# Hybrid mLSTM/gMLP layer with experts: router loads on another queue, tables in four strips, later bias rows

**Profile.** The page is one execution under the profiler, slowest core; times in us unless marked ns, Lnnn a source line. Parts: engine busy times, 40 slices in busy tenths (PEclk is TensorE's granted clock), DMA queues, the critical chain, the costliest instruction groups (busy, mean ns, idle before and its releaser), DMA issues.

```text
span 1298.9 us, 28681 instructions
## 1 busy us (share of the span) xinstructions
PE 1131.2 (87%) x11031; PEld 519.3 (40%) x11032; DVE 496.7 (38%) x1245; ACT 201.7 (16%) x293; POOL 217.6 (17%) x384
## 2 busy tenths in 40 slices
PE   8999999989989998989989898989797989797750
PEld 4445554534434443434444333434343434343320
DVE  1393453564423432423343332323233323232317
ACT  2104321111111111111111111111111111111101
POOL 1000112001212221212221111212121212121112
PEclk9999999989979999989999999999899999999995
DMA  9308307668999999999999999999999999999997
GB/s 352 119 33 280 109 1 300 242 234 341 419 422 405 412 425 427 425 426 427 424 426 426 423 425 425 424 425 424 422 426 426 424 427 422 422 426 424 425 419 278
DMA packets 67945, 472.84 MB, mean 364 GB/s; under 512 B 9072, under 2 KB 27052, under 8 KB 42704
## 3 DMA queue, kind: packets, MB, share of 16 engines
q1 hardware_dynamic: 57928, 447.29, 83.4%
q0 software_dynamic: 7776, 20.46, 4.1%
q10 hardware_dynamic: 2216, 4.75, 1.0%
HBM read 447.43 MB, written 25.04 MB: 364 GB/s over the span
## 4 chain that ended last, share of the span: by engine, by line
DMA 58%; PE 30%; SPq 6%; DVE 3%; issue 3%; ACT 0%; POOL 0%; POOLq 0%; DVEq 0%; ACTq 0%
DMA W<-in_w_up_dram 55%; PE B L1271 11%; PE B L1569 8%; PE B L1423 3%; PE B L1586 3%; PE B L1302 2%; SPq L314 2%; SPq L319 1%; SPq L397 1%; DMA W<-in_b_router_dram 1%; SPq L399 1%; DMA hres<-misc,idx_s 1%; DVE W L1233 1%; DMA W<-in_w_in_dram 0%; DVE W L1234 0%
## 5 line engine op out<-in xcount | busy, mean ns | idle before, releaser
L1569 PE MATMUL B<-W,misc 128*32 128x512 f32 x4992 | 593.4, 622 | 114.7 <-DMA W<-in_w_up_dram 90.4
L1569 PEld LDWEIGHTS B<-W,misc 128*32 128x32 f32 x4992 | 186.0, 113 | 469.9 <-issue 463.8
L1586 PE MATMUL B<-W,misc 128*32 128x256 f32 x4992 | 286.8, 380 | 1.1 <-DVE misc L1178 0.9
L1586 PEld LDWEIGHTS B<-W,misc 128*32 128x32 f32 x4992 | 191.3, 111 | 119.0 <-issue 50.0
L1158 DVE TENSOR_TENSOR misc<-B,misc 128x512 f32<-128x512 f32 x78 | 54.0, 692 | 409.0 <-PE B L1569 408.3
L696 ACT ACTIVATE misc<-misc 128x256 f32<-128x256 f32 x78 | 32.5, 416 | 821.1 <-DVE misc L1162 821.1
L1271 PE MATMUL B<-W 128*128 128x512 f32 x320 | 140.2, 593 | 0.0
L513 POOL COPY idx_g<-idx_tab 128x1 uint32 (+1 forms) x77 | 14.3, 185 | 583.3 <-DVE misc L1192 559.2
L696 ACT ACT_TABLE_LOAD x78 | 100.1, 1283 | 9.3 <-DVE idx_tab L1141 7.9
L525 POOL DMA_INDIRECT yrow<-misc,idx_s x75 | 75.1, 1002 | 135.0 <-DVE misc L1180 135.0
L1271 PEld LDWEIGHTS B<-W 128*128 128x128 f32 x320 | 59.6, 190 | 69.1 <-issue 69.1
(11 more groups left out here) (294 smaller groups left out, 514.9 us busy)
## 6 DMA issues: line engine op xcount, KB each, us to landing
W<-in_w_up_dram SPq DMA_DIRECT2D x128, 2048.0 KB, 13.3
W<-in_w_down_dram SPq DMA_DIRECT2D x64, 2048.0 KB, 9.8
W<-in_w_in_dram SPq DMA_DIRECT2D x5, 2048.0 KB, 19.8
yrow<-W SPq DMA_DIRECT2D x1, 8192.0 KB, 40.9
W<-yrow SPq DMA_DIRECT2D x4, 2048.0 KB, 19.9
W<-in_x_dram SPq DMA_DIRECT2D x8, 512.0 KB, 6.8
W<-in_w_out_dram SPq DMA_DIRECT2D x1, 4096.0 KB, 15.7
W<-in_w_in_dram SPq DMA_DIRECT2D x2, 1024.0 KB, 7.0
```

The costliest lines, as they stand in the source:

```text
L1569: ins = mm(B[0][BT * j:BT * (j + 1), :].rearrange("p (g h c) -> p g h c", g=2, h=2), xT[:, BT * k:BT * (k + 1)], up(par)[:, k, :, :, P * j ...
L1586: ins = mm(B[5][BT * j:BT * (j + 1), 0:QC], aT[:, BT * q:BT * (q + 1)], down(par)[:, q, QC * j:QC * (j + 1)], start=(q == 0), stop=(q == N ...
```

**Timings so far.**

| | us |
|---|---|
| median of 3 executions | 1299.21 (1298.92 to 1302.57) |
| the profiled execution | 1301.6 |
| its span | 1298.9 |
| TensorE busy with matmuls | 1131.2 (87%) |
| VectorE busy | 496.7 (38%) |
| ScalarE busy | 201.7 (16%) |
| GpSimd busy | 217.6 (17%) |

**Task.**

```python
def reference(x, ...):
    xn = rms_norm(h, norm1_gain)
    h = h + hybrid_mixer(xn, ...)          # projection, mLSTM heads, spatial gating, w_out
    hn = rms_norm(h, norm2_gain)
    h = h + moe_ffn(hn, w_router, b_router, w_up, b_up, w_down, b_down)
    return rms_norm(h, final_gain)

def moe_ffn(x, ...):                        # 512 tokens, D = 1024, top 4 of 32 experts
    logits = x @ w_router + b_router
    top_logit, top_idx = lax.top_k(logits, 4)
    gate = jax.nn.softmax(top_logit, axis=-1)
    # the 2048 (token, expert) pairs are sorted by expert and padded to blocks
    hb = xb @ w_up[e] + b_up[e]             # 1024 -> 2048
    act = h_glu * sigmoid(1.702 * h_glu) * (h_lin + 1.0)    # after clamping at 7
    y  = (act @ w_down[e] + b_down[e]) * g  # 1024 -> 1024, added to the token's row
```

**Change tried.** Four loads (two broadcast halves of the second norm's gain, the router's weights, the router's bias) move from SyncE's queue to ScalarE's, to the same point of the data flow, with the router's weights first. TensorE waits for them at the first `router_strips` and no longer at the first `router_turn`. The 16 matmuls of a table write four column strips in turn, each a sum of four, and the matrix that spreads the table (now 128 rows, from `fold32`) adds the four sums; the copies in between take 128 partitions instead of 32. In the expert loop the up bias row is asked for before piece 3 instead of before piece 1, and the down bias row after piece 5 instead of before piece 4.

```diff
@@ shapes
-        tok_s, gate_s = r(48).bitcast(f16)[0:BT, :], r(96)[0:BT, :]
+        tok_s, gate_s = r(48).bitcast(f16), r(96)
@@ SyncE, first part
             sp.wait_ge(s_hgr, NT)
-            for n in range(2):
-                sp.dma_start(n2row[n], norm2_gain[:, 512 * n:512 * (n + 1)].broadcast_to([P, 512])).then_inc(s_n2row, 16)
-            sp.dma_start(wr, w_router[0].rearrange("(k p) n -> p k n", p=P)).then_inc(s_n2row, 16)
-            sp.dma_start(rb, b_router.broadcast_to([P, NE])).then_inc(s_n2row, 16)
             first(1, 1)
@@ SyncE, expert loop
                     for n in range(6):
                         sp.wait_ge((*m_u, m_yh, m_y)[n], done)
                         sp.nop(nofuse=True)
-                        if n == 1:
+                        if n == 3:
                             sp.wait_ge(m_z, done)
                             sp.nop(nofuse=True)
                             load_bias_up(sp, par, e)
-                        if n == 4:
-                            sp.wait_ge(m_ys, done)
-                            sp.nop(nofuse=True)
-                            load_bias_dn(sp, par, e)
                         if n >= AHEAD:
                             sp.wait_ge(s_w[par][n - AHEAD], 16 * i + 16)
                         load_piece(sp, par, n, e)
+                    sp.wait_ge(m_ys, done)
+                    sp.nop(nofuse=True)
+                    load_bias_dn(sp, par, e)
@@ ScalarE, ahead of squares_h(0)
+            act.wait_ge(s_p, NT * H)
+            act.wait_ge(s_hm, NT)
+            act.wait_ge(s_hgr, NT)
+            act.dma_start(wr, w_router[0].rearrange("(k p) n -> p k n", p=P)).then_inc(s_n2row, 16)
+            act.dma_start(rb, b_router.broadcast_to([P, NE])).then_inc(s_n2row, 16)
+            for n in range(2):
+                act.dma_start(n2row[n], norm2_gain[:, 512 * n:512 * (n + 1)].broadcast_to([P, 512])).then_inc(s_n2row, 16)
@@ VectorE, routing_constants
-                V.tensor_copy(spread, ident[0:BT, 0:BT].unsqueeze(1).broadcast_to([BT, H, BT]))
-                V.tensor_reduce(fold32, ident[:].rearrange("p (a n) -> p n a", a=4), AXX, ALU.add)
+                link(V.tensor_reduce(fold32, ident[:].rearrange("p (a n) -> p n a", a=4), AXX, ALU.add))
+                V.tensor_copy(spread, fold32.unsqueeze(1).broadcast_to([P, H, BT]))
@@ TensorE, router_turn(c) and router_strips(c)
                 if c >= 1:
                     pe.wait_ge(s_nTe, 2 * c)
-                else:
-                    pe.wait_ge(s_n2row, 64)
...
             def router_strips(c):
+                if c == 0:
+                    pe.wait_ge(s_n2row, 64)
@@ TensorE, table
                 for a in range(NT * TOPK):
-                    ins = mm(B[bank][0:BT, 0:NBMAX], U[:, a, :], G[:, a, :], start=(a == 0), stop=(a == NT * TOPK - 1))
+                    s = a % 4
+                    ins = mm(B[bank][BT * s:BT * (s + 1), 0:NBMAX], U[:, a, :], G[:, a, :], start=(a < 4), stop=(a >= 12))
```

More of the change, by code:

```diff
@@ L226, in hybrid_layer @@
         lo16, hi16 = r(8).bitcast(f16), r(8).bitcast(f16)
-        tok_s, gate_s = r(48).bitcast(f16)[0:BT, :], r(96)[0:BT, :]
-        spread16 = r(64).bitcast(f16)[0:BT, :].rearrange("p (j t) -> p j t", j=H)
-        spread = r(128)[0:BT, :].rearrange("p (j t) -> p j t", j=H)
+        tok_s, gate_s = r(48).bitcast(f16), r(96)
+        spread16 = r(64).bitcast(f16).rearrange("p (j t) -> p j t", j=H)
+        spread = r(128).rearrange("p (j t) -> p j t", j=H)
         G32 = R[:, 14360:15896].rearrange("p (a g) -> p a g", a=16)
@@ L683, in _ @@
                             (gelu_vg, 2), (squares_vg, 2), (squares_gating, 0), (gelu_u, 2), (squares_gating, 1),
-                            (gelu_vg, 3), (squares_vg, 3), (squares_gating, 2), (gelu_u, 3), (squares_gating, 3),
-                            (squares_h, 0), (squares_h, 1), (squares_h, 2), (squares_h, 3)):
+                            (gelu_vg, 3), (squares_vg, 3), (squares_gating, 2), (gelu_u, 3), (squares_gating, 3)):
                 step(c)
+            act.wait_ge(s_p, NT * H)
[5 more added lines that the diff above has]
+                act.dma_start(n2row[n], norm2_gain[:, 512 * n:512 * (n + 1)].broadcast_to([P, 512])).then_inc(s_n2row, 16)
+            for c in range(NT):
+                squares_h(c)
             act.wait_ge(s_v8, 1)
@@ L1009, in routing_constants @@
                 V.tensor_copy(tokm, tokm_i)
-                V.tensor_copy(spread16, ident[0:BT, 0:BT].unsqueeze(1).broadcast_to([BT, H, BT]))
-                V.tensor_copy(spread, ident[0:BT, 0:BT].unsqueeze(1).broadcast_to([BT, H, BT]))
                 V.tensor_scalar(part_i[:, 1:2], part_i[:, 0:1], 5, None, ALU.logical_shift_right)
@@ L1020, in routing_constants @@
                 link(V.tensor_scalar(expb, ones, partf[:, 0:1], None, ALU.mult))
-                V.tensor_reduce(fold32, ident[:].rearrange("p (a n) -> p n a", a=4), AXX, ALU.add)
+                link(V.tensor_reduce(fold32, ident[:].rearrange("p (a n) -> p n a", a=4), AXX, ALU.add))
+                V.tensor_copy(spread16, fold32.unsqueeze(1).broadcast_to([P, H, BT]))
+                V.tensor_copy(spread, fold32.unsqueeze(1).broadcast_to([P, H, BT]))
             for c in range(NT):
@@ L1129, in _ @@
             dve.wait_ge(s_tabs, 1)
-            V.tensor_copy(tok_s, B[5][0:BT, 0:NBMAX]).then_inc(s_small_tab, 1)
+            V.tensor_copy(tok_s, B[5][:, 0:NBMAX]).then_inc(s_small_tab, 1)
             dve.wait_ge(s_order, 1)
@@ L1146, in gates_done @@
                 dve.wait_ge(s_tabs, 2)
-                V.tensor_copy(gate_s, B[1][0:BT, 0:NBMAX]).then_inc(s_small_tab, 1)
+                V.tensor_copy(gate_s, B[1][:, 0:NBMAX]).then_inc(s_small_tab, 1)
                 dve.wait_ge(s_spread, 2)
```

**Outcome.** New time over old: 1.0075, so slower.

The changed kernel takes 1310.74 us (median of 6 executions, 1306.97 to 1313.57) beside 1299.45 us for the kernel before (median of 6). The ratio is 1.0075 (95% interval 1.006 to 1.009): 9.8 us slower at 1299.45 us, 7.8 to 11.7 by the interval. The profiled execution was the quickest of the six, 1306.97 us with a span of 1305.2 us, so the trace shows only about 6 us of the loss; the other five lie between 1309.95 and 1313.57.

The account below looks back on a forecast made before the run. TensorE's order of work was taken to bound the kernel up to about 300 us, then the weight stream at 424 GB/s. 1299.2 + 9 (loads) + 0 (tables) - 3 (bias rows) = 1305 us, range 1290 to 1308.

Parts of the forecast that it names:

- the tables, put at nothing: First table: 0.84 us, ending while VectorE is in the bias shuffle until 295.46, so four strips at once save 0 us.
- the loads would come late and the strips start about 9 us later: First router strips: router loads share the DMA engines with five weight pieces, so strips come about 9 us later than before.
- this costs 9 us in all: Whole kernel: the strips' delay of about 9 us enters the forecast sum in full, as +9 us.
- The saving without any wait: First router strips: without any wait they would start near 223.5, about 4.9 us saved and passed on whole.
- the later bias rows save 3 us: Expert loop: pieces 1 and 2 no longer wait for a block's end; early and behind many-block experts, about 3 us saved.
- One hole that the forecast named, at 310 to 315 us: Weight stream at 310 to 315 us: DMA share 0.77, a hole that the later bias rows would fill.
- The way to the other side: Router loads: several packets per turn, landing before 223.5, save 4.9 + 3 us: 1291 us; faster by over 0.3%: chance 0.38.

**Why the prediction was right in direction and too low.**

Outright: the kernel became 9.8 us slower (ratio 1.0075) mainly because the router's four loads, moved to ScalarE's queue, share the DMA engines with five 2 MB weight pieces and land at 236.1 us, some 15 us later than they could; TensorE waits 13.4 us for them. With these loads moved alone the kernel took 11.6 us more than before (ratio 1.0089). With the same loads on the same queue, but three of the five pieces held back until they had landed, it took 6.5 us less than before (0.995). The step of the forecast that failed is the tables, put at nothing: alone they cost 2.6 us.

- **That the loads would come late and the strips start about 9 us later: right.** They landed at 236.1 us, where before they had landed at 222.7, and the strips started 8.1 us later in the changed kernel. No run shows what the forecast's term of 9 us stands on; what the runs show in its place is these 8.1 us, and 9.5 us with the loads moved alone (237.51 against 228.06). On average each DMA engine has 92 packets of the router's queue (1,472 in all from 201 to 240 us) beside 40 packets of 16 KB of the five pieces, and from 210 to 220 us the two queues moved 272 and 271 packets, one for one. Holding back 24 of the 40 packets per engine shortened the landing from 28.0 to 13.3 us, by 14.7 us; the 24 packets are 14.9 us of transfer, an estimate at 0.62 us each (16 KB at a sixteenth of 424 GB/s).
- **That this costs 9 us in all: low, but within the noise.** Alone it cost 11.6 us, with an interval of 8.7 to 14.6. The forecast let the delay at the strips pass through unchanged. In the traces it grows: after its wait of 13 us TensorE runs at a lower clock (0.50 at 236 to 237 us, 0.58 from 237 to 240), so 8.1 us at the strips are 9.7 us at the end of the output projection, and with the loads moved alone 9.4 us at 402 us are 11.6 us at 444 us, behind an expert of many blocks whose last up matmuls ran at a lower clock (3.42 us instead of 1.92). One trace does not show whether that second growth comes with the delay or by chance. (The saving without any wait was put at 4.9 us; 228.06 less 223.5 is 4.6.)
- **That the tables in four strips cost nothing: this step failed.** It was argued, from the first table (0.84 us) alone, that the end was hidden behind VectorE. Hidden it was, and the sum stopped there; the second table (2.83 us) and what TensorE does in the time set free were not looked at. But the time taken from TensorE became idle time, as it still had to wait for VectorE. TensorE had 0.47 us of it before the matmuls that spread the second table; now it had 2.44 us, and the first full block began at the lower clock (0.50): 9.97 us instead of 7.08 in the changed kernel, 9.63 with the tables changed alone. Alone they cost 2.6 us (ratio 1.002, 1.001 to 1.003), about the size of that block's loss (9.63 - 7.08 = 2.55). The clock is told by rows (0.50 over the block's first 5 us); that the idle time lowered it is the reading that fits them, as both kernels with the short tables show it and the four without (the kernel before, the two with the loads moved, the one with the bias rows later) have 7.07 or 7.08 us. That such a loss is passed on can be read from the changed kernel beside the kernel with the bias rows later alone, which asks in the same order: the block starts 8.7 us later (308.74 against 300.02) and ends 11.6 us later, and SyncE's asking for the up bias rows is 11.6 us late behind it (333.0 against 321.4). The trace of the tables alone does not show it, since there the block started 2.7 us early by other stretches at the full clock. So the price of 2.6 us is measured, and that block is its likely but not its proven place.
- **That the later bias rows save 3 us: right in sign, half the size.** Alone they saved 6.0 us (0.9954, 0.9936 to 0.9971; that is 3.8 to 8.3 us). Pieces 1 and 2 leave without waiting for the last block's end. One hole that the forecast named, at 310 to 315 us, was not filled (DMA share 0.70): it belongs to piece 0. The gain is from 320 to 340 us (386 to 426 GB/s, 1.9 us) and from 400 to 440 (395 and 402 to 422 and 430, 2.6 us); the profiled execution was 3.7 us shorter in all.

The three parts alone add up to 11.6 + 2.6 - 6.0 = 8.2 us, within the interval of the whole (7.8 to 11.7), so no large effect of one part on another is needed; a small one is not ruled out, as the sum is itself uncertain by some 4 us (an estimate from the three intervals). The forecast of 1305 us had +9, 0 and -3. With the table term at its measured 2.6 us it would have been 1307.6. The other two errors cancel: the loads cost 2.6 us more than forecast and the bias rows saved 3.0 us more. So the three measured terms make 8.2 us, or about 1307.4; the remaining 1.6 us to the measured 9.8 us lie within the noise, and the median of 1310.74 is a further 1.5 us up, because the two medians lie 11.3 us apart where the ratio gives 9.8. The way to the other side, loads landed before 223.5 us, did not come about with all five pieces asked for, where the router's queue got one packet for one (271 beside 272), but it is what the kernel with three pieces held back shows: strips at 223.73 instead of 228.06, and the first full block 4.9 us earlier. Its gain of 6.5 us has an interval of about 4.2 to 8.8 us, so 4.9 us is enough to explain it; in its trace SyncE is 4.4 to 5.2 us ahead at the down bias rows of every expert.

**What to carry to other kernels.**

A small load that the critical path waits for was not made early here by a queue of its own: beside a queue of 16 KB packets it moved one small packet for one large (271 beside 272 in 10 us) and landed after 28.2 us, where it had taken 14.3. Count packets, not bytes, and ask for the large pieces behind it only when it has landed: with three of five pieces held back it landed after 13.3 us. And before work is taken off an engine that then waits all the same, look at what runs on it next: here 1.96 us saved ahead of a wait were followed by 2.55 us lost at a lower clock (0.50). And compare a trace with a trace stage by stage: a stretch at the other clock, here 1.7 us at a time, can hide or feign a loss of this size.

**What the runs showed of the hardware that was not expected.**

- With the tables changed alone, TensorE was idle for 1.37 us, worked for 1.0 us and was idle for 2.44 us; its clock was 1.00 up to 296 us, 0.66 in the microsecond in which that idle time ended, and 0.50 from there to 303 us, through 0.74 us of work, 0.82 us of idle time and 5 us of matmuls without a break. In the kernel before, with 0.63 us idle, 3.0 us of work, 0.47 and 0.95 us idle in the same places, it stayed at 1.00.
- Two hardware queues of one core moved one packet for one, though one carried 0.03 MB and the other 3.93 MB (271 and 272 packets in 10 us).
- On ScalarE, issuing the two broadcast loads behind the router's weights and bias took 10.33 us in the changed kernel, and 8.83 us with the pieces held back. SyncE's issue of the last router load took 9.94 us before. The engine that issues was held for that time in all three; ScalarE had nothing else to do then (its next work, at 218.36 us, waited 13.83 us for VectorE and not for the queue).
